# Routed expert rows added into one set of rows instead of two, each scatter behind the landing before it

## Chip, cores and metric

The kernel runs on one core of a Trainium2 chip. The metric is the time of one execution on the device in microseconds (us). Before the change it is 2071.95 us, the median of 3 runs (2071.57 to 2074.09). A smaller time is better.

## The reference

One step of a decoder layer for 1024 prompt tokens and 8 sample tokens, 1032 rows of 1024 floats. Attention and a recurrent branch give x1 (the output of the first layer norm). What matters here is the second half of the layer:

```python
scores = sigmoid(x1 @ w_router)                       # 64 experts
_, e_idx = top_k(scores + router_bias, 6)             # 6 experts for each row
w = take_along_axis(scores, e_idx, axis=1)
w = w / sum(w, axis=-1, keepdims=True) * 2.5
y[e] = (silu(x @ w_gate[e]) * (x @ w_up[e])) @ w_down[e]   # for the rows x that chose e
routed = segment_sum(y * w, row)                      # six addends for each row
ffn = routed + swiglu(x1, w_sh_gate, w_sh_up, w_sh_down)
out = layer_norm(ALPHA * x1 + ffn, ln2_g, ln2_b)
```

Everything is 32-bit float. The layer norm takes mean and variance over the 1024 columns of a row.

## The kernel before

The program is written by hand for each engine: TensorE (matmuls), VectorE, ScalarE, GpSimd and SyncE each have a list of instructions that they run in order, with waits on semaphores between them. A DMA adds 16 to its semaphore when it has landed.

**Blocks.** The rows of an expert are handled in blocks of at most 128. With these inputs there are 65 blocks: one for each of the 64 experts, and one more for an expert with more than 128 rows. The loop takes two blocks a turn, in two halves s = 0 and s = 1 of each buffer; i counts the pairs (0 to 31), and the 65th block is a spare one behind the loop, in half 0.

For pair i and half s the engines do this:

- *GpSimd* (`rows_in`, L3083): four indirect DMAs gather the rows of x1 for a block from DRAM into `xg` (128 rows, a quarter of the columns each).
- *VectorE* (`rows_T`, L2885): transposes them into `xgT` (L2888).
- *TensorE* (`full`, L1654): gate and up matmuls (L1638), transposition of the hidden rows (L926), down matmuls (L1649). An expert's weights (3 MB) come by DMAs from SyncE's queue into six sets of buffers, some pairs ahead (L820, L828).
- *ScalarE and VectorE* (`act_down` L2104, `dve_down` L2896): multiply the result by the weight w of each row and put it into half s of `ysb`. Ahead of that they wait until the scatter of that half in the pair before has landed (semaphore `yd0` or `yd1`). `dve_down` then does `rows_T` for the next pair.
- *GpSimd* (`rows_out`, L3090): one indirect DMA scatters the 128 rows of `ysb` into DRAM and adds them to what is there (`compute_op=ALU.add`).

A row of the output gets six addends from six blocks. Two scatters that add to the same DRAM row must not be in flight together. The kernel therefore has two sets of 1032 accumulated rows in `expert_rows`, at rows `ACC[0]` and `ACC[1]`: half 0 adds to the first, half 1 to the second. The first set starts from ALPHA * x1 plus the shared expert (stored at L860), the second from zeros (nine stores by GpSimd at L3037, with the memset at L3029). Within one set the waits for `yd` ahead of the refill of `ysb` keep the scatters apart.

**Order on GpSimd's queue.** It is written out by hand in `turn` (L3107): scatter 0, four gathers for half 0 of two pairs later, scatter 1, four gathers for half 1. Ahead of each scatter and each group of gathers stands `pause_after` (L3078): a tiny instruction that waits for the one before it. In the last pair both scatters come first, then the gathers (L3128 to L3131). Then comes the spare block.

**The end.** SyncE waits for all landings of half 1 and reads the second set back into SBUF (`other`, L910), then for those of half 0 and reads the first set (`rows1`, L912), in groups of tiles. TensorE adds the two sets into PSUM by matmuls with the identity (`sum_of`, L1706). For each of the nine tiles (eight of 128 rows, one of 8) ScalarE makes the mean in one pass from PSUM (L2154), the sum of squares in a second from SBUF (L2155) and the root (L2156). VectorE applies them in two passes (L2944, L2947), and SyncE stores the tile (L917).

**Early on**, while the x1 rows are made, SyncE checks that the 14 clearing stores of GpSimd have landed (`set_out`, L808); five of these clear the routing table.

Of the kernel before, what the change touches and what calls it, by code (L numbers as in the profile page):

```python
# [21 lines left out]
P = 128  # L22
D = 1024
# [174 lines left out]
def build(nc, a, o, x1_dram, y_dram):  # L198
    ctx = ExitStack()
    with ctx:  # L200
# [274 lines left out]
        ACC = [ACC0, ACC0 + NTOK]  # L475
        x1_quarters = x1_dram.rearrange("t (q c) -> (t q) c", q=4)
        y_rows = y_dram.rearrange("b p d -> (b p) d")[0:ACC0 + 2 * NTOK, :]
        acc_rows = [y_rows[r0:r0 + NTOK, :] for r0 in ACC]
        other = at(12256, NT, D)
# [3 lines left out]
        zeros, unused = at(640, D), at(640 + D, D)  # L483
        assert 640 + 2 * D <= 2768
# [27 lines left out]
        OTHER_IN = {0: (s_xin[0], 128 + 80 + 16), 4: (s_xin[1], 128 + 64 + 32)}  # L512
# [167 lines left out]
        def _(sp):  # L680
# [118 lines left out]
            for m, t in enumerate(TAIL):  # L799
# [51 lines left out]
            for t in range(NT):  # L851
                n = rows_of(t)
                sp.wait_ge(sem("acc_done"), t + 1)
                if t in (4, 6):
                    sp.wait_ge(sem("x1_out"), 16 * (NT + t))
                if t == 4:
                    gate_up_in(5, 5)
                if t == 6:
                    down_in(5, 5)
                sp.dma_start(acc_rows[0][t * P:t * P + n, :], x1tok[0:n, t, :]).then_inc(sem("x1_out"), 16)  # L860
# [47 lines left out]

            sp.wait_ge(sem("yd1"), landed[1])
            rows_back(other, acc_rows[1], OTHER_IN)  # L910
            sp.wait_ge(sem("yd0"), landed[0])
            rows_back(rows1, acc_rows[0], Y_IN)  # L912
            for t in range(NT):
# [3 lines left out]
                sp.dma_start(dst, rows1[0:n, t, :]).then_inc(out_done, 16)  # L917
# [3 lines left out]
        def _(pe):  # L921
# [784 lines left out]
            def sum_of(t, rows, last):  # L1706

                n = rows_of(t)
                for c in range(2):
                    ins = mm(PS[0:n, 2 * (t % 4) + c, :], ident[0:n, 0:n], rows[0:n, t, c * 512:(c + 1) * 512], start=not last, stop=last, skip_group_check=True)  # L1710
                return ins

            pe.wait_ge(*OTHER_IN[0])
            for t in range(4):
                if t == 2:
                    pe.wait_ge(sem("y_ev"), blocks + 2)
                    pe.wait_ge(sem("y_ev2"), blocks + 2)
                sum_of(t, other, False)
            for t in range(NT):
                if t == 4:  # L1720
                    pe.wait_ge(*OTHER_IN[4])
                if t >= 4:
                    pe.wait_ge(sem("centred"), t - 3)
                    sum_of(t, other, False)
# [435 lines left out]
        def _(dve):  # L2160
# [577 lines left out]
            def choose(t):  # L2738
# [13 lines left out]
                if j >= NR:  # L2752
                    dve.wait_ge(sem("held"), 6 + 2 * (j - NR + 1))
# [60 lines left out]
            dve.wait_ge(sem("held"), 6 + 2 * NA + 2)  # L2814
# [136 lines left out]
        def _(pool):  # L2951
# [77 lines left out]
            G.memset(zeros, 0.0).then_inc(sem("held"), 1)  # L3029
            G.memset(unused, 0.0).then_inc(sem("held"), 1)  # L3030
            G.memset(pairs_a.rearrange("p a k c -> p (a k c)"), 0.0).then_inc(sem("held"), 1)
            pool.wait_ge(sem("held"), 5)
            G.memset(unused[:, ::8], SKIP).then_inc(sem("held"), 1)
            pool.wait_ge(sem("held"), 6)
            for t in range(NT):
                n = rows_of(t)
                pool.dma_start(acc_rows[1][t * P:t * P + n, :], zeros[0:n, :]).then_inc(sem("set_out"), 16)  # L3037
# [3 lines left out]
            pool.wait_ge(sem("set_out"), 16 * (NT + 5))  # L3041
            h = 6
# [47 lines left out]
            def rows_out(i, s, step=None):  # L3090
# [4 lines left out]
                pause_after(i * 4 + (s * 2 if step is None else step))  # L3095
                G.indirect_dma_start(out=y_rows, out_offset=bass.IndirectOffsetOnAxis(ap=dsts[:, s:s + 1], axis=0),  # L3096
                                     in_=ysb[:, s, :], in_offset=None,
                                     bounds_check=ACC0 + 2 * NTOK - 1, oob_is_err=False, compute_op=ALU.add).then_inc(sem(f"yd{s}"), 16)

            def rows_after_next(i, s, step=None):  # L3100
# [3 lines left out]
                pause_after(i * 4 + (s * 2 + 1 if step is None else step))  # L3104
                rows_in(s)

            def turn(i):  # L3107
                for s in range(2):
                    rows_out(i, s)
# [77 lines left out]
```

## Time and profile before

| | us |
|---|---|
| median of 3 runs | 2071.95 |
| the profiled execution, its own time | 2069.14 |
| its span, first to last instruction | 2067.2 |
| TensorE busy in it | 2010.5 |
| VectorE busy | 1045.3 |
| ScalarE busy | 588.7 |
| GpSimd busy | 654.3 |
| expert loop, from the first scatter to the last one's issue | 1349.1 to 2023.1 |

The profile is of one execution. PE is TensorE (PEld its loading of weights), DVE is VectorE, ACT ScalarE, POOL GpSimd, SP SyncE; a q behind the name is the engine's sequencer. Times are in us from the start of the span; L3096 is line 3096 of the kernel. In a timeline a row is: start, duration, engine, line, operation, what it writes and reads, shape, count, and in brackets the idle time of the engine ahead of it with what ended it. "DMA to landing" is the time from the issue of a DMA to its last semaphore increment.

### The profile page before, as it was taken

To read this page: it belongs to the slowest core of one execution; us is meant where nothing else is said; L and a number is where in the kernel's file an instruction comes from. 1 tells how busy PE (TensorE), PEld (TensorE's weight loads), DVE (VectorE), ACT (ScalarE), POOL (GpSimd) and SP (SyncE) were. 2 spreads that over 40 slices of the span, in tenths; PEclk is the share of its full clock that TensorE was granted. 3 is DMA by queue.
4 is the path that set the end of the run, shared out by engine and by line. 5 is a ranking of instruction groups with operands and counts; after the bars stand their busy time and mean duration, and the time that the engine had idled before them with its cause. 6 is when DMAs were issued, how large, how long until landed. Compare 5 with 4: busy or idle time off the path is not lost. (4 is left out here: it accounts for less than half of the span.)

```text
span 2067.2 us, 28054 instructions
## 1 busy us (share of the span) xinstructions
PE 2010.5 (97%) x9648; PEld 1254.6 (61%) x9648; DVE 1045.3 (51%) x2002; ACT 588.7 (28%) x1343; POOL 654.3 (32%) x831
## 2 busy tenths in 40 slices
PE   8998999999999999999999999999999999999997
PEld 6454665677788878888885556444444444444442
DVE  4548888753577683354444874332332323232335
ACT  1226777534165551111111120011111111111115
POOL 0005665522000001000000343356565655656552
PEclk9999999999999999999999999999999999999998
DMA  7303000286211114112313326899999999999976
GB/s 228 131 21 114 2 2 2 101 307 269 62 41 36 27 41 170 31 52 82 96 27 140 96 70 251 302 359 360 366 362 362 342 372 348 346 362 364 353 216 248
DMA packets 149080, 385.54 MB, mean 187 GB/s; under 512 B 31819, under 2 KB 89887, under 8 KB 125091
## 3 DMA queue, kind: packets, MB, share of 16 engines
q1 hardware_dynamic: 114395, 290.99, 38.0%
q0 software_dynamic: 32144, 91.68, 15.1%
q10 hardware_dynamic: 2432, 1.41, 0.3%
q8 instruction: 69, 1.13, 0.2%
q14 instruction: 40, 0.33, 0.0%
HBM read 347.22 MB, written 60.55 MB: 197 GB/s over the span
## 5 line engine op out<-in xcount | busy, mean ns | idle before, releaser
L1413 PE MATMUL PS<-arena 128*128 128x258 f32 x2352 | 514.7, 381 | 3.0 <-DVE arena L2653 2.7
L1413 PEld LDWEIGHTS PS<-arena 128*128 128x128 f32 x2352 | 445.6, 190 | 70.2 <-issue 3.1
L1638 PE MATMUL PS<-arena 128*128 128x512 f32 x1040 | 459.3, 594 | 1.5 <-issue 1.5
L1736 ACT ACTIVATE arena<-PS 128x258 f32<-128x258 f32 (+14 forms) x443 | 190.5, 441 | 610.9 <-PE PS L1413 238.1
L1638 PEld LDWEIGHTS PS<-arena 128*128 128x128 f32 x1040 | 192.9, 190 | 241.1 <-issue 233.3
L3086 POOL DMA_INDIRECT arena<-x_rows,tokall x276 | 278.7, 1010 | 97.9 <-issue 69.5
L1649 PE MATMUL PS<-arena 128*128 128x512 f32 x520 | 233.9, 592 | 0.5 <-ACT arena L1736 0.5
L2894 DVE TENSOR_TENSOR arena<-PS,arena 128x256 f32<-128x256 f32 x65 | 27.6, 425 | 341.2 <-ACT arena L2101 341.2
L1649 PEld LDWEIGHTS PS<-arena 128*128 128x128 f32 x520 | 96.4, 191 | 109.2 <-issue 108.6
L2888 DVE STREAM_TRANSPOSE arena<-arena 128x1024 f32<-128x1024 f32 x67 | 135.8, 2028 | 22.3 <-DMA arena<-x_rows,tokall 22.2
L2984 POOL TENSOR_SCALAR arena<-arena 128x384 f32<-128x384 f32 (+3 forms) x192 | 118.8, 636 | 32.6 <-DVE arena L2353 31.0
L3060 POOL COPY arena<-arena 128x6 f32<-128x6 f32 (+1 forms) x6 | 1.2, 192 | 388.9 <-DVE slotall L2765 388.9
L3081 POOL TENSOR_TENSOR pause<-izero 128x1 int32<-128x1 int32 x130 | 56.2, 432 | 208.7 <-DVE arena L2902 206.9
L2101 ACT ACTIVATE arena<-PS 128x256 f32<-128x256 f32 x65 | 25.0, 384 | 319.9 <-PE PS L1638 319.9
L3096 POOL DMA_INDIRECT expert_rows<-arena,dsts x65 | 105.4, 1621 | 23.5 <-issue 22.2
L1566 PE MATMUL PS<-arena 128*128 128x512 f32 x256 | 112.1, 595 | 0.0
L1848 ACT ACTIVATE arena<-PS,arena 128x384 f32<-128x384 f32 (+3 forms) x192 | 104.5, 554 | 13.0 <-DVE arena L2325 9.5
L926 PEld LDWEIGHTS PS<-arena 128*128 128x128 f32 (+6 forms) x488 | 65.1, 158 | 68.4 <-issue 50.4
L1044 PE MATMUL PS<-arena 128*128 128x512 f32 x224 | 103.6, 598 | 0.0
L3029 POOL MEMSET arena<- 128x1024 f32 x1 | 1.0, 952 | 292.3 <-PEq L124 292.3
L2962 POOL DMA_INDIRECT arena<-in_cmp,tokall x32 | 30.7, 960 | 192.3 <-PE PS L1044 160.6
L1093 PE MATMUL PS<-arena 64*128 64x384 f32 (+3 forms) x384 | 81.3, 501 | 10.6 <-ACT arena L1848 7.1
(363 smaller groups left out, 2413.6 us busy)
## 6 DMA issues: line engine op xcount, KB each, us to landing
arena<-in_w_exp_down SPq DMA_DIRECT2D x65, 1024.0 KB, 31.3
arena<-in_w_exp_gate SPq DMA_DIRECT2D x55, 1024.0 KB, 10.8
arena<-in_w_exp_up SPq DMA_DIRECT2D x55, 1024.0 KB, 30.9
arena<-in_w_in SPq DMA_DIRECT2D x33, 512.0 KB, 5.3
arena<-in_w_exp_gate SPq DMA_DIRECT2D x10, 768.0 KB, 10.2
arena<-in_w_exp_up SPq DMA_DIRECT2D x10, 768.0 KB, 23.0
expert_rows<-arena POOLq DMA_DIRECT2D x12, 512.0 KB, 8.8
arena<-in_x_prompt SPq DMA_DIRECT2D x9, 512.0 KB
```

The source lines that it names most:

```text
L1044: return mm(PS[:, bank, :], lhs, rhs, start=i in (0, 1, 3, 4) and k == 0, stop=k == 3, skip_group_check=True)
L1093: ins = mm(PS[:, b + g, 0:n], qrT[GP[g], u["j"], q], kvT[GP[g], col, c0:c0 + n], start=True, stop=True)
L1413: ins = mm(PS[:, bank, 0:QT], lhs[:, l0 + k, :], right[:, r0 + k, c0:c0 + QT], start=first and k == 0, stop=k == kh - 1, skip_group_check= ...
L1566: ins = mm(PS[:, 2 * (m % 2) + c, :], mT[:, k, t * P:(t + 1) * P], wout[:, k, c * 512:(c + 1) * 512], start=k == 0, stop=k == KT - 1)
L1638: ins = mm(PS[:, 2 + s, :].rearrange("p (h n) -> p h n", h=2), xgT[:, s, k, :], chunk(w, k), start=k == 0, stop=k == KT - 1)
L1649: ins = mm(PS[:, 4 + 2 * s + c, :], hT[:, s, k, :], down_w[w][:, k, c * 512:(c + 1) * 512], start=k == 0, stop=k == 1)
L1736: return fn(out, in_, ACT.Copy)
L1848: E.do(fn(probs(u)[:, g, :, :], PS[:, b + g, 0:u["n"] * P].rearrange("p (t c) -> p t c", c=P), ACT.Exp, bias=negm[:, h, kd, u["chunk"], g: ...
L2888: V.transpose(xgT[:, s].rearrange("p k (i b) -> p k i b", b=32), xg[:, s, :].rearrange("p (i a k) -> p k i a", i=4, k=KT)).then_inc(sem("x ...
L2984: ins = G.tensor_scalar(v, v, weight, tot[:, h, kd, g:g + 1], ALU.mult, ALU.mult)
L3086: G.indirect_dma_start(out=xg[:, s, i * 256:(i + 1) * 256], out_offset=None, in_=x1_quarters, in_offset=bass.IndirectOffsetOnAxis(ap=idxs[ ...
L3096: G.indirect_dma_start(out=y_rows, out_offset=bass.IndirectOffsetOnAxis(ap=dsts[:, s:s + 1], axis=0), in_=ysb[:, s, :], in_offset=None, bo ...
```

## The change

The two sets become one: `ACC` holds the same first row twice, so both halves add to the rows that start from ALPHA * x1 plus the shared expert. The zeros and the nine stores that set the second set go.

Since two scatters may now add to the same row, each waits for the landing of the one before it: scatter 1 of pair i for scatter 0 of pair i (`yd0`), scatter 0 of pair i for scatter 1 of pair i - 1 (`yd1`), except the very first. The wait stands on GpSimd ahead of the pause. The last pair runs through the same `turn` as the others, so its scatter 1 stands behind the four gathers of half 0.

At the end only one set is read back, after both semaphores. `sum_of` and all its matmuls go. ScalarE waits for the rows itself and makes both passes from SBUF (`rows1`), with half 0 of `ysb` as the place for results that nobody reads; an extra Sqrt on one column ahead of the tiles loads its function table. VectorE reads `rows1` and writes `finals`, which is stored.

```diff
-        ACC = [ACC0, ACC0 + NTOK]
+        ACC = [ACC0, ACC0]
...
-        other = at(12256, NT, D)
+        finals = at(12256, NT, D)
+        spent = ysb[:, 0, :]
...
@@ SyncE
-                    sp.wait_ge(sem("set_out"), 16 * (NT + 5))
+                    sp.wait_ge(sem("set_out"), 16 * 5)
...
+            sp.wait_ge(sem("yd0"), landed[0])
             sp.wait_ge(sem("yd1"), landed[1])
-            rows_back(other, acc_rows[1], OTHER_IN)
-            sp.wait_ge(sem("yd0"), landed[0])
-            rows_back(rows1, acc_rows[0], Y_IN)
+            rows_back(rows1, acc_rows, Y_IN)
             for t in range(NT):
                 m, n = t, rows_of(t)
                 sp.wait_ge(sem("fin_done"), m + 1)
...
-                sp.dma_start(dst, rows1[0:n, t, :]).then_inc(out_done, 16)
+                sp.dma_start(dst, finals[0:n, t, :]).then_inc(out_done, 16)
@@ TensorE
-            def sum_of(t, rows, last):
...
-            for t in range(NT):
-                if t == 4:
-                    pe.wait_ge(*OTHER_IN[4])
-                if t >= 4:
-                    pe.wait_ge(sem("centred"), t - 3)
-                    sum_of(t, other, False)
-                if t in Y_IN:
-                    pe.wait_ge(*Y_IN[t])
-                E.do(sum_of(t, rows1, True), sem("summed"))
@@ ScalarE
+            E.do(fn(st4[:, 3, 7:8], eps, ACT.Sqrt))
             for t in range(NT):
                 n = rows_of(t)
-                s, w = st4[0:n, t % 4, :], other[0:n, t, :]
-                act.wait_ge(sem("summed"), t + 1)
+                s, x, w = st4[0:n, t % 4, :], rows1[0:n, t, :], spent[0:n, :]
+                if t in Y_IN:
+                    act.wait_ge(*Y_IN[t])
                 if t >= 4:
                     act.wait_ge(sem("fin_done"), t - 3)
-                E.step(fn(w.rearrange("p (a b) -> p a b", a=2), PS[0:n, 2 * (t % 4):2 * (t % 4) + 2, :], ACT.Identity, scale=-1.0 / D, accum_out=s[:, 0:1]), sem("totalled"))
-                E.step(fn(w, w, ACT.Square, bias=s[:, 0:1], scale=-float(D), accum_out=s[:, 1:2]))
+                E.step(fn(w, x, ACT.Identity, scale=-1.0 / D, accum_out=s[:, 0:1]), sem("totalled"))
+                E.step(fn(w, x, ACT.Square, bias=s[:, 0:1], accum_out=s[:, 1:2]))
@@ VectorE
-                s, y = st4[0:n, t % 4, :], rows1[0:n, t, :]
+                s, x, y = st4[0:n, t % 4, :], rows1[0:n, t, :], finals[0:n, t, :]
                 dve.wait_ge(sem("totalled"), t + 1)
-                E.do(stt(y, PS[0:n, 2 * (t % 4):2 * (t % 4) + 2, :].rearrange("p a b -> p (a b)"), s[:, 0:1], lnw[0:n, 2, :], ALU.add, ALU.mult), sem("centred"))
+                E.do(stt(y, x, s[:, 0:1], lnw[0:n, 2, :], ALU.add, ALU.mult))
@@ GpSimd
-            G.memset(zeros, 0.0).then_inc(sem("held"), 1)
...
-            for t in range(NT):
-                n = rows_of(t)
-                pool.dma_start(acc_rows[1][t * P:t * P + n, :], zeros[0:n, :]).then_inc(sem("set_out"), 16)
...
-            def rows_out(i, s, step=None):
+            def rows_out(i, s, first=False):
 
                 pool.wait_ge(sem("y_ev"), i * 2 + s + 3)
                 pool.wait_ge(sem("y_ev2"), i * 2 + s + 3)
                 pool.wait_ge(sem(f"ix{s}"), i * 2 + 3)
-                pause_after(i * 4 + (s * 2 if step is None else step))
+                if s == 1:
+                    pool.wait_ge(sem("yd0"), i * 16 + 16)
+                elif not first:
+                    pool.wait_ge(sem("yd1"), i * 16)
+                pause_after(i * 4 + s * 2)
...
-            turn(0)
-            with pool.Fori(1, NE // 2 - 1) as i:
+            turn(0, True)
+            with pool.Fori(1, NE // 2) as i:
                 turn(i)
-            for s in range(2):
-                rows_out(NE // 2 - 1, s, s)
-            for s in range(2):
-                rows_after_next(NE // 2 - 1, s, 2 + s)
```

## Rows read from the trace of the kernel before

**Rows 1.** The page: busy time, share of the span and instructions of TensorE.

```profile
PE 2010.5 (97%) x9648; PEld 1254.6 (61%) x9648; DVE 1045.3 (51%) x2002; ACT 588.7 (28%) x1343; POOL 654.3 (32%) x831
```

**Rows 2.** Timeline of TensorE: the first gate and up matmuls of two pairs.

```profile
1709.94 10.56 PE L1638 MATMUL PS<-arena 128*128 128x512 f32 x24
...
1731.10 10.46 PE L1638 MATMUL PS<-arena 128*128 128x512 f32 x24
```

**Rows 3.** Scatters: all 65; landing of all, then issued at 1793.35, 1800.68, 1356.51, 2007.03.

```profile
L3096 POOL DMA_INDIRECT expert_rows<-arena,dsts x65: 1561/1623/1642, 1349.1 to 2023.1; - x65
...
DMA to landing us min/median/max: 6.0/10.9/13.2
...
DMA to landing us min/median/max: 10.2/10.2/10.2
...
DMA to landing us min/median/max: 12.5/12.5/12.5
...
DMA to landing us min/median/max: 9.6/9.6/9.6
...
DMA to landing us min/median/max: 6.2/6.2/6.2
```

**Rows 4.** Timeline behind the loop: GpSimd, TensorE and ScalarE.

```profile
2007.03 1.61 POOL L3096 DMA_INDIRECT expert_rows<-arena,dsts  x1 [0.54 <-issue]
...
2034.42 3.70 PE L1710 MATMUL PS<-arena 128*128 128x512 f32 x8 [0.56 <-DMA arena<-expert_rows]
...
2040.34 1.00 ACT L2154 ACTIVATE arena<-PS 128x1024 f32<-128x1024 f32 x1
...
2042.94 1.00 ACT L2154 ACTIVATE arena<-PS 128x1024 f32<-128x1024 f32 x1
```

**Rows 5.** Timeline of GpSimd in the loop: pause, scatter 0, scatter 1, last gather.

```profile
1708.00 0.19 POOL L3081 TENSOR_TENSOR pause<-izero 128x1 int32<-128x1 int32 x1 [6.14 <-DVE arena L2902]
1708.73 1.61 POOL L3096 DMA_INDIRECT expert_rows<-arena,dsts  x1 [0.55 <-issue]
...
1716.29 1.62 POOL L3096 DMA_INDIRECT expert_rows<-arena,dsts  x1 [0.16 <-issue]
...
1722.26 0.99 POOL L3086 DMA_INDIRECT arena<-x_rows,tokall  x1 [0.30 <-issue]
```

**Rows 6.** First half of the loop: busy by engine, granted clock, DMA share, GB/s.

```profile
1349.12:1685.00 335.88, 335.88 (x828) 151.34 (x827) 104.02 (x158) 50.63 (x127) 194.51 (x223) 1.00 1.01 360
```

**Rows 7.** The chain of work that ended last, near the loop's end: start, duration, what.

```profile
1904.24 38.36 DMA arena<-in_w_exp_up
...
1963.97 0.85 issue
1964.82 7.10 PE PS L1638 x16
...
1986.99 10.72 PE PS L1638 x24
```

**Rows 8.** Timeline of VectorE: half a result weighted, and a transposition of half 1.

```profile
1707.03 0.74 DVE L2902 TENSOR_SCALAR arena<-PS,arena 128x512 f32<-128x512 f32 x1
...
1732.26 2.03 DVE L2888 STREAM_TRANSPOSE arena<-arena 128x1024 f32<-128x1024 f32 x1
```

**Rows 9.** Landing of the four gathers issued from 1718.30 to 1722.26.

```profile
DMA to landing us min/median/max: 6.0/7.1/10.0
```

**Rows 10.** The chain of work that ended last, at the end of the span.

```profile
2023.12 7.66 DMA expert_rows<-arena,dsts
...
2060.75 1.11 ACT arena L2154 x2
...
2063.67 1.27 DVE arena L2947
```

**Rows 11.** The tiles' second pass on ScalarE: count, busy, mean ns, idle before.

```profile
L2155 ACT ACTIVATE arena<-arena 128x1024 f32<-128x1024 f32 x8 | 9.2, 1149 | 0.3
```

**Rows 12.** The page: the memset ahead of the clearing stores, and GpSimd's idle time.

```profile
L3029 POOL MEMSET arena<- 128x1024 f32 x1 | 1.0, 952 | 292.3 <-PEq L124 292.3
```

More of the change, by code:

```diff
@@ L474, in build @@
         ACC0 = NE * CHUNKS
-        ACC = [ACC0, ACC0 + NTOK]
+        ACC = [ACC0, ACC0]
         x1_quarters = x1_dram.rearrange("t (q c) -> (t q) c", q=4)
-        y_rows = y_dram.rearrange("b p d -> (b p) d")[0:ACC0 + 2 * NTOK, :]
-        acc_rows = [y_rows[r0:r0 + NTOK, :] for r0 in ACC]
-        other = at(12256, NT, D)
+        y_rows = y_dram.rearrange("b p d -> (b p) d")[0:ACC0 + NTOK, :]
+        acc_rows = y_rows[ACC0:ACC0 + NTOK, :]
+        finals = at(12256, NT, D)
+        spent = ysb[:, 0, :]
         rows1 = at(30784, NT, D)
@@ L482, in build @@
         table_entries = y_dram.rearrange("b p (r c) -> (b p r) c", c=8)[0:ACC0 * P, :]
-        zeros, unused = at(640, D), at(640 + D, D)
-        assert 640 + 2 * D <= 2768
+        unused = at(640, D)
         pgidx = isb("pgidx", [P, BD])
@@ L1705, in _ @@
                                         spare(q, 3)
-            def sum_of(t, rows, last):
-                n = rows_of(t)
[L1709 to L1717, printed above, removed]
-                sum_of(t, other, False)
-            for t in range(NT):
-                if t == 4:
-                    pe.wait_ge(*OTHER_IN[4])
-                if t >= 4:
-                    pe.wait_ge(sem("centred"), t - 3)
-                    sum_of(t, other, False)
-                if t in Y_IN:
-                    pe.wait_ge(*Y_IN[t])
-                E.do(sum_of(t, rows1, True), sem("summed"))
         @block.scalar
@@ L2813, in _ @@
             E.step(tt(posb, PS[:, 6, 0:NR * NE].rearrange("p (t e) -> p t e", e=NE), first_of.unsqueeze(1).broadcast_to([P, NR, NE]), ALU.add))
-            dve.wait_ge(sem("held"), 6 + 2 * NA + 2)
+            dve.wait_ge(sem("held"), 5 + 2 * NA + 2)
             for j in range(NA, NT):
@@ L3028, in _ @@
                 pool.wait_ge(m, 2)
-            G.memset(zeros, 0.0).then_inc(sem("held"), 1)
             G.memset(unused, 0.0).then_inc(sem("held"), 1)
             G.memset(pairs_a.rearrange("p a k c -> p (a k c)"), 0.0).then_inc(sem("held"), 1)
+            pool.wait_ge(sem("held"), 4)
+            G.memset(unused[:, ::8], SKIP).then_inc(sem("held"), 1)
             pool.wait_ge(sem("held"), 5)
-            G.memset(unused[:, ::8], SKIP).then_inc(sem("held"), 1)
-            pool.wait_ge(sem("held"), 6)
-            for t in range(NT):
-                n = rows_of(t)
-                pool.dma_start(acc_rows[1][t * P:t * P + n, :], zeros[0:n, :]).then_inc(sem("set_out"), 16)
             for r in range(0, ACC0, P):
@@ L3040, in _ @@
                 pool.dma_start(table_rows[r:r + n, :], unused[0:n, :]).then_inc(sem("set_out"), 16)
-            pool.wait_ge(sem("set_out"), 16 * (NT + 5))
-            h = 6
+            pool.wait_ge(sem("set_out"), 16 * 5)
+            h = 5
             for j, t in enumerate(TAIL):
@@ L3094, in rows_out, with rows_after_next, turn @@
                 pool.wait_ge(sem(f"ix{s}"), i * 2 + 3)
-                pause_after(i * 4 + (s * 2 if step is None else step))
+                if s == 1:
[3 more added lines that the diff above has]
+                pause_after(i * 4 + s * 2)
                 G.indirect_dma_start(out=y_rows, out_offset=bass.IndirectOffsetOnAxis(ap=dsts[:, s:s + 1], axis=0),
                                      in_=ysb[:, s, :], in_offset=None,
-                                     bounds_check=ACC0 + 2 * NTOK - 1, oob_is_err=False, compute_op=ALU.add).then_inc(sem(f"yd{s}"), 16)
-            def rows_after_next(i, s, step=None):
+                                     bounds_check=ACC0 + NTOK - 1, oob_is_err=False, compute_op=ALU.add).then_inc(sem(f"yd{s}"), 16)
+            def rows_after_next(i, s):
                 pool.wait_ge(sem("xgT_made"), i * 2 + s + 3)
                 pool.wait_ge(sem(f"ix{s}"), i * 2 + 4)
-                pause_after(i * 4 + (s * 2 + 1 if step is None else step))
+                pause_after(i * 4 + s * 2 + 1)
                 rows_in(s)
-            def turn(i):
+            def turn(i, first=False):
                 for s in range(2):
-                    rows_out(i, s)
+                    rows_out(i, s, first=first)
                     rows_after_next(i, s)
```

5 lines of the change are left out of this document (2 added, 3 removed).

## The prediction

> **What bounds the kernel now.** I read the busy times first, then the expert loop on TensorE and GpSimd, the landings of the scatters, and the end. TensorE is busy for 97% of the span [rows 1]: work elsewhere costs nothing until it makes TensorE wait. In the loop a pair of experts takes TensorE 21.2 us, from one start of 24 gate and up matmuls to the next [rows 2]. From the first scatter of pair 0 at 1349.1 to the first scatter of pair 31 at 2007.03 there are 31 pairs and 657.9 us, 21.22 each [rows 3, 4].
>
> The change works on GpSimd's queue. For a pair it issues scatter 0, four gathers, scatter 1, four gathers. Scatter 0 stands at 1708.73, scatter 1 at 1716.29, 7.6 us later, with no wait for a landing between them [rows 5]. From issue to landing the 65 scatters take 6.0 to 13.2 us, median 10.9. A scatter 0 deep in the loop took 10.2; a scatter 1, which follows four gathers closely in the same queue, 12.5; the first scatter after the weights had come, 6.2 [rows 3]. So today both scatters of a pair are in flight together, which two separate sets of rows allow. The 16 DMA engines have no room: their share is 1.01 over the first half of the loop [rows 6], which is where a scatter takes 10 us. The loop's end shows it too: the chain goes through a transfer of up weights, issued at 1904.24 and 38.36 us on its way, and pairs start at 1964.82 and 1986.99, 22.2 apart: DMA alone would give about 22.2 [rows 7].
>
> **The change, part by part.** A difference of 0.2%, some 4 us, is about what a measurement of this kernel can tell from no change.
>
> *The waits on the scatters.* Scatter 1 of a pair now waits until scatter 0 has landed, and the next scatter 0 until scatter 1 has: 64 new waits in one chain that never overlaps itself. One link is a landing plus the way to the next issue. The trace has that way behind another releaser: VectorE's half of the result is done at 1707.77 (1707.03 and 0.74) [rows 8], GpSimd's pause instruction starts at 1708.00 and the scatter at 1708.73 [rows 5]: 0.95 us. For the landing I take 10.2, of a scatter that meets no gathers close ahead. In the new order a scatter goes out 11.15 us after the one before (10.2 and 0.95), some 5 us after the last of the gathers between them, so it resembles today's scatter 0. Two links are 22.3 us, against TensorE's 21.2. The bounds for a landing are 6.2 (no weights in flight; two links of 7.15 cost nothing) and 12.5 (gathers close ahead, for the second link).
>
> Queued behind each new wait on GpSimd are that scatter and four gathers of rows for two pairs later, and TensorE has no reserve against those. Scatter 1 moves from 7.6 to 11.15 us after scatter 0. The last of its gathers is issued 6.0 us behind it (1716.29 to 1722.26) [rows 5], the slowest takes 10.0 to land [rows 9], the transposition 2.0 [rows 8]: 29.2 us after scatter 0. The matmuls that need them begin 29.3 after it: the 24 from 1731.10 are the first block's 16 and the second's first 8, so the second block starts two thirds of 10.46 later, at 1738.1 [rows 2]. What the scatters lose, TensorE then loses too, pair by pair. VectorE and ScalarE already wait for a half's landing before they refill it; the later one comes 21.35 us after scatter 0, the gathers at 27.2, so that old wait does not decide.
>
> Sum of the loop: weights are coming for 29 of the 31 steps; for the last two I leave 21.2, as a scatter then lands in 6.2 [rows 3]. 29 times 22.3 and 2 times 21.2 make 689.1, against 657.9: **31.2 us longer**. TensorE's granted clock is 1.00 in the loop [rows 6], and behind a pause of 0.85 us ahead of 1964.82 the next 16 matmuls took 7.10 us [rows 7], 0.44 each, as many of the 24 in 10.46 do [rows 2]; idle of about 1.1 us a pair is near that, so I set no cost for the clock. Should it fall to half, matmuls would take twice as long for a while, and the forecast would lie in the upper part of its range.
>
> Here a rule of the Trainium skill speaks otherwise. The page "DMA: Bandwidth & Descriptors", section "Anatomy of one DMA — SWDGE (gpsimd) path", fits a DMA from GpSimd as about 2.0 us and its bytes at 436 GB/s. By it these 512 KB would take an estimated 3.2 us, two links 8.3, the loop would lose nothing, and the sum would be the gain at the end alone. The quietest scatter of this trace took 6.0 [rows 3], so the sum goes by the rows.
>
> *Last pair.* Today both its scatters are issued ahead of its eight gathers; now they keep the loop's order. Scatter 1 leaves 7.6 us after scatter 0, as today in the loop (a landing of 6.2 and 0.95 is over by then), and its last gather is done 7.0 later (1716.29 to 1722.26 and 1.0) [rows 5]: 14.6, and the pause brings the final scatter to about 15.5 at the earliest. It leaves 16.1 after scatter 0 today (2007.03 to 2023.12 [rows 4, 10]) since the last block's result is not ready sooner. That result hides the move by 0.6 us; without this cover the shortfall would be paid one for one.
>
> *The end.* Today: final scatter at 2023.12, landed 7.66 later; rows read back; TensorE's sums; ScalarE; VectorE [rows 10]. The 7.66 stands beside 4 MB of the other set being read back, which falls away: 6.2 instead, 1.5 gained. From that landing, 2030.78, to the span's end at 2067.2 it is 36.4 us. Anew: the first tile's rows are there 3.6 after the landing (TensorE starts on them at 2034.42 [rows 4]). Then ScalarE and VectorE set the pace. ScalarE's tiles start 2.60 apart today, at 2040.34 and 2042.94, the first pass reading PSUM in 1.00 [rows 4]. It now reads SBUF: at best 1.00 again, at worst 1.15, as the second pass [rows 11]. I take 1.15, of the same shape, source and engine: 2.75 a tile, 22.0 for eight. VectorE's two passes of 1.27 [rows 10] fit beside it. The last tile takes 4.2 from ScalarE's start to VectorE's end (2060.75 to 2064.94 [rows 10]), the output and the rest 2.3 as today. Together 32.1, so 4.3 saved. TensorE's 36 sums of half a tile go, and ScalarE's function table is loaded before the rows are there. **The end saves 5.8 us.** With 2.60 a tile it is 7.0; with the old landing of 7.66, 4.3.
>
> *Clearing.* GpSimd has nine stores and a memset less, and SyncE's later check asks for five landings, not 14. GpSimd sat idle for 292.3 us before the memset [rows 12], and the loop needs the rows only at 1349.1: nothing. Had another transfer waited behind those stores, it would be a gain of a few microseconds; a loss is excluded, as nothing is added there.
>
> Sum: 31.2 less 5.8, 25.4 longer. The profiled execution had 2069.14 us, 2.8 below the median of 2071.95; I forecast 2094.5 for a profiled execution and 2097 against the median.
>
> **The rivals.** *Hidden chain, faster.* It decides at a landing of 9.65 us, where two links are 21.2. If longer pairs leave the DMA engines idle at the right moments, landings fall below that. For: unloaded they take 6.2, and one early in the loop took 9.6 [rows 3]. Against: DMA alone gives 22.2 a pair [rows 7], so at 22.3 the engines are still all but full. Then the end alone counts: 2071.95 less 5.8, 2066. The skill's fit, named above, would give this one; the trace's landings are far longer.
>
> *Just showing.* Landings settle between 9.65 and 9.9, pairs between 21.2 and 21.7: 2066 to 2080, about 2073, no change that can be told.
>
> *Long second link.* The gathers between the scatters are still in the queue, and scatter 1 keeps its 12.5. Two links are 24.6, the loop 29 times 24.6 and 42.4, 755.8, 97.9 longer: 2164. For: 12.5 is today's row [rows 3]. Against: today it leaves right behind the gathers, after 0.16 us of idle [rows 5], in the new order some 5 us later.
>
> *The forecast's own range.* Landings of 9.9 to 10.9 (the median of all 65), pairs of 21.7 to 23.7: 2080 to 2138.
>
> **How the numbers follow.** Forecast 0.64, long second link 0.12, just showing 0.10 (a third of it above the bound), hidden 0.14. Slower by over 0.2%: 0.64, 0.12 and 0.03, 0.79; within it 0.07; faster 0.14. The range reaches from 2065, to take in the hidden chain, to 2135; it leaves out the long second link and the edges, under 2 in 10.
>
> **What would show each step.** Right: on GpSimd scatter 1 stands about 11 us behind scatter 0, and each scatter just under 1 us behind the landing before it; pairs start about 22.3 apart on TensorE from the first few on, with about 1 us of idle in each; landings have a median near 10.2; ScalarE's tiles at the end follow each other by 2.6 to 2.75 us. Wrong: pairs still 21.2 apart with landings under 9.65 (hidden), or one landing in two above 12 (long link). Should scatters land in 10 us and TensorE keep 21.2 all the same, my claim that it has no reserve against the gathers has failed.

## The result, and the profile after

The changed kernel takes **2087.74 us** (median of 6 runs, 2085.92 to 2089.96), the kernel before on the same chip 2072.12 (6 runs, 2069.42 to 2074.11). The ratio is 1.0074, 95% interval 1.0064 to 1.0085: **15.6 us, or 0.74%, slower**, some four times what a measurement can tell from no change. The forecast was 2097.

The profiled execution took 2089.96 us with a span of 2088.1, where the one of before had 2069.14 and 2067.2, so the two spans are 20.9 apart. That splits at two scatters. The first one starts at 1352.52 (before: 1349.1 [rows 3]), 3.4 later; the 63rd, scatter 0 of pair 31, at 2036.04 (2007.03 [rows 4]), so the loop takes 683.5 instead of 657.9, 25.6 more; from there to the end of the span it is 52.06 instead of 60.17, 8.1 less. The 3.4 lie ahead of everything that the change touches in the loop, and differ from run to run: in the experiments below the first scatter starts anywhere between 1348.4 and 1353.4. The loop and the end are the change: 17.5, near the 15.6 of the medians.

The page of the changed kernel: TensorE's busy time, the chain of work that ended last, and groups of instructions.

```profile
PE 1986.0 (95%) x9576; PEld 1242.4 (59%) x9576; DVE 1042.4 (50%) x2002; ACT 588.9 (28%) x1344; POOL 649.2 (31%) x821
...
DMA 28%; PE 6%; issue 2%; DVE 1%; POOL 1%; POOLq 0%; ACT 0%; DVEq 0%; ACTq 0%
...
L1636 PE MATMUL PS<-arena 128*128 128x512 f32 x1040 | 464.6, 596 | 22.2 <-DVE arena L2865 21.9
...
L2865 DVE STREAM_TRANSPOSE arena<-arena 128x1024 f32<-128x1024 f32 x67 | 135.6, 2025 | 97.0 <-DMA arena<-x_rows,tokall 97.0
...
L3054 POOL TENSOR_TENSOR pause<-izero 128x1 int32<-128x1 int32 x130 | 61.6, 474 | 221.8 <-DMA expert_rows<-arena,dsts 196.5
```

TensorE falls from 97% busy [rows 1] to 95%, and the chain is now one of DMA. The three groups tell the route, read from the bottom: GpSimd's pause instructions sat idle for 196.5 us behind landings of scatters; VectorE's transposition waited 97.0 us for gathered rows; the gate and up matmuls waited 21.9 us for the transposition. In the kernel before, GpSimd waited for no landing of a scatter in the loop, and the transposition 22.2 us in all for rows. ScalarE now waits too, 92.4 us in all, until a half's scatter has landed and it may refill that half, but what TensorE's own idle time ends with is the transposition.

The timeline of GpSimd (start, duration, engine, line, instruction; in brackets the idle time before and what ended it) shows the links:

```profile
1707.78 1.63 POOL L3073 DMA_INDIRECT expert_rows<-arena,dsts  x1 [0.55 <-issue]
...
1718.03 0.19 POOL L3054 TENSOR_TENSOR pause<-izero 128x1 int32<-128x1 int32 x1 [3.29 <-DMA expert_rows<-arena,dsts]
1718.76 1.62 POOL L3073 DMA_INDIRECT expert_rows<-arena,dsts  x1 [0.54 <-issue]
...
1728.27 0.19 POOL L3054 TENSOR_TENSOR pause<-izero 128x1 int32<-128x1 int32 x1 [2.54 <-DMA expert_rows<-arena,dsts]
1729.00 1.61 POOL L3073 DMA_INDIRECT expert_rows<-arena,dsts  x1 [0.54 <-issue]
```

Where scatter 1 stood 7.6 us behind scatter 0 [rows 5], each scatter now stands 10 to 12 behind the one before it, and the pause ahead of it is released by that one's landing. The chain of waits has the landings themselves (start, duration, what):

```profile
1707.78 10.09 DMA expert_rows<-arena,dsts
...
1718.76 9.35 DMA expert_rows<-arena,dsts
```

The first of these lands at 1717.87, 0.89 us ahead of the next issue, the second at 1728.11, again 0.89 ahead. All the scatters of the run, with their landings:

```profile
L3073 POOL DMA_INDIRECT expert_rows<-arena,dsts x65: 1612/1623/1633, 1352.5 to 2052.0; - x65
...
DMA to landing us min/median/max: 4.0/10.2/11.2
```

The median is 10.2 and none reaches the 12.5 that a scatter 1 took before [rows 3]. TensorE's timeline, gate and up matmuls of two pairs and the start of a third:

```profile
1705.58 7.11 PE L1636 MATMUL PS<-arena 128*128 128x512 f32 x16
1713.76 3.67 PE L1636 MATMUL PS<-arena 128*128 128x512 f32 x8 [1.07 <-DVE arena L2865]
...
1728.06 10.56 PE L1636 MATMUL PS<-arena 128*128 128x512 f32 x24
...
1749.21 6.17 PE L1636 MATMUL PS<-arena 128*128 128x512 f32 x14
```

The pair from 1705.58 takes 22.5, with 1.07 us of idle ahead of the second block; the next one 21.15. So it goes by turns: pairs between 21.1 and 23.1, on average 22.2. By stretches of the loop and the end (busy time of the five engines, granted clock, DMA share, GB/s):

```profile
1352.52:1685.00 332.48, 322.70 (x788) 143.28 (x787) 99.05 (x154) 48.48 (x121) 182.59 (x210) 1.00 1.01 356
1685.00:1996.20 311.20, 298.79 (x728) 132.00 (x727) 91.10 (x141) 45.29 (x114) 170.34 (x196) 1.00 0.97 343
1996.20:2036.04 39.84, 39.84 (x100) 18.17 (x99) 11.61 (x18) 5.63 (x14) 24.37 (x29) 1.00 0.57 142
2036.04:2088.10 52.06, 12.34 (x29) 4.95 (x28) 30.89 (x38) 27.42 (x54) 18.09 (x20) 0.66 0.53 179
```

TensorE was busy for all of 335.88 us in the first half [rows 6]; now it idles for 9.8 us there and 12.4 in the second part, at a granted clock of 1.00 throughout. In the third stretch, the last four scatters, it is busy without a gap.

Might the weights' own traffic hold the pairs at 22.2, since the DMA engines are full in both kernels? The two pages have the transfers of up weights (count, size, median us from issue to landing), before and then after:

```profile
arena<-in_w_exp_up SPq DMA_DIRECT2D x55, 1024.0 KB, 30.9
...
arena<-in_w_exp_up SPq DMA_DIRECT2D x55, 1024.0 KB, 15.8
```

They land in half the time now, and TensorE waits for none of them in the changed loop, so the weights do not hold it there. In the kernel before they fell behind instead: a transfer of 1 MB issued at 1344.23 took 7.0 us, one at 1947.93 took 39.0, and the pairs from 1942.64, 1964.82 and 1986.99 each began within 0.1 us of a landing of up weights (the first of these is that of 38.36 us in [rows 7]). Its 21.2 us a pair therefore used up weights fetched ahead. In a much longer loop the two kernels might lie closer together, which no run here shows.

The tail of the chain of waits:

```profile
2052.03 3.96 DMA expert_rows<-arena,dsts
2056.01 4.45 DMA arena<-expert_rows
2060.48 1.16 ACT arena L2131 x2
...
2063.46 1.28 DVE arena L2924
2064.74 1.20 DVE arena L2921
...
2066.10 1.28 DVE arena L2924
```

The last scatter lands after 3.96 instead of 7.66 [rows 10], ScalarE starts 4.5 behind that landing, and VectorE's two passes pace the tiles, 2.64 apart.

### The profile page after: what moved, and what is told of

Its sections match the earlier page's. It is cut to its first block and busy times, and to the rows that moved or that the text cites. A ratio compares the mean times of both kernels' runs of the same rounds, so it can differ in the third digit from the quotient of the medians.

```text
span 2088.1 us, 27961 instructions
## 1 busy us (share of the span) xinstructions
PE 1986.0 (95%) x9576; PEld 1242.4 (59%) x9576; DVE 1042.4 (50%) x2002; ACT 588.9 (28%) x1344; POOL 649.2 (31%) x821
## 5 line engine op out<-in xcount | busy, mean ns | idle before, releaser
L1636 PE MATMUL PS<-arena 128*128 128x512 f32 x1040 | 464.6, 596 | 22.2 <-DVE arena L2865 21.9
L1711 ACT ACTIVATE arena<-PS 128x258 f32<-128x258 f32 (+14 forms) x443 | 190.5, 441 | 643.7 <-PE PS L924 245.6
L3054 POOL TENSOR_TENSOR pause<-izero 128x1 int32<-128x1 int32 x130 | 61.6, 474 | 221.8 <-DMA expert_rows<-arena,dsts 196.5
L2961 POOL TENSOR_SCALAR arena<-arena 128x384 f32<-128x384 f32 (+3 forms) x192 | 119.3, 643 | 33.8 <-DVE arena L2330 32.1
L2084 ACT ACTIVATE arena<-PS,arena 128x512 f32<-128x512 f32 x65 | 44.7, 688 | 164.3 <-DMA expert_rows<-arena,dsts 92.4
## 6 DMA issues: line engine op xcount, KB each, us to landing
arena<-in_w_exp_down SPq DMA_DIRECT2D x65, 1024.0 KB, 16.1
arena<-in_w_exp_up SPq DMA_DIRECT2D x55, 1024.0 KB, 15.8
```

The source lines that it names most:

```text
L1636: ins = mm(PS[:, 2 + s, :].rearrange("p (h n) -> p h n", h=2), xgT[:, s, k, :], chunk(w, k), start=k == 0, stop=k == KT - 1)
L1711: return fn(out, in_, ACT.Copy)
L2961: ins = G.tensor_scalar(v, v, weight, tot[:, h, kd, g:g + 1], ALU.mult, ALU.mult)
```

## The experiments

My theory: the loop's loss comes from the waits alone, through landings that are as long as they are because the weights share the DMA engines; the end's gain is separate; clearing is worth nothing. The rivals: the single set of rows costs something of its own; the landings don't depend on the load; the way from landing to issue, or the order on the queue, matters more than the landing. Runs of before are those on the same chip: 2073.61 (9 runs) beside the waits, the end, the pause and the unrolled loop, 2074.04 (11) beside the gathers, the weights, the clearing and GpSimd's sums, 2073.82 (9) beside the last.

**The waits alone**, in the kernel before, which keeps its two sets and its end:

```diff
 def rows_out(i, s, step=None, first=False):
 ...
+    if s == 1:
+        pool.wait_ge(sem("yd0"), i * 16 + 16)
+    elif not first:
+        pool.wait_ge(sem("yd1"), i * 16)
     pause_after(i * 4 + (s * 2 if step is None else step))
```

> The kernel before, two sets and its own end, with nothing but the waits for the landing before on each scatter. Theory (the chain of scatters alone slows the loop): landings of about 10.2 us, the way to the next issue 0.9, so 22.2 us a pair in place of 21.2; the loop 25 us longer, the end as before, 2072 and 25, so 2094 to 2100 us, slower than the changed kernel by the 8 us that its end saves. Rival (adding both halves into the same rows is what costs, through longer landings on shared rows): with two sets the landings drop below 9.6, pairs stay at 21.2, and the time is about 2072.

Measured: 2098.07 us, ratio 1.0118 (1.0102 to 1.0133). Every scatter, with its landing:

```profile
L3100 POOL DMA_INDIRECT expert_rows<-arena,dsts x65: 1562/1623/1641, 1353.4 to 2053.1; - x65
...
DMA to landing us min/median/max: 6.1/10.2/10.7
```

The loop takes 679.8, a pair 22.1, landings 10.2 as in the changed kernel. So the waits alone carry the loss, and the rival fell, which needed landings under 9.6 with two sets. That both halves add to the same rows of DRAM costs little if anything: the changed kernel's loop is 3.7 us longer than this one, that of the run with the clearing kept (below) 2.8, and from one profile each this can't be told from nothing. Not all of the 24.5 us over the kernel before is the loop's. This run keeps the old last pair, with both scatters ahead of its gathers; its scatter 1 now waits there, the gathers leave later, and the final scatter leaves 19.9 us behind the 63rd instead of 16.1. From the 63rd scatter to the end of the span it is 63.2 us instead of 60.2.

**The end alone**: the changed kernel without the waits, which needs two sets again (the second cleared as before). Only the first is read back, so the output lacks the addends of half 1.

```diff
-    if s == 1:
-        pool.wait_ge(sem("yd0"), i * 16 + 16)
-    elif not first:
-        pool.wait_ge(sem("yd1"), i * 16)
...
-ACC = [ACC0, ACC0]
+ACC = [ACC0, ACC0 + NTOK]
```

> The changed kernel with two sets again (the second cleared as before), no waits between the scatters, and its own short end, which reads back the first set alone: the addends of the blocks of half 1 are left out of the output. Theory: the loop is as before, 657 to 658 us from the first scatter to the first of pair 31, and the end saves 8 us, so 2062 to 2066. Rival (the end saves less when the loop ends early, as the final scatter's landing was shorter for other reasons): the final landing is 6 us or more, and the time 2066 to 2069.

Measured: 2065.5 us, ratio 0.9962 (0.9949 to 0.9976). The chain of waits at the last scatter:

```profile
2024.46 4.51 DMA expert_rows<-arena,dsts
2028.99 3.69 DMA arena<-expert_rows
```

The loop is back at 658.0, with pairs of 21.2; the end saves what it saves in the changed kernel. By the medians 24.5 from the waits and -8.1 from the end make 16.4, against 15.6 measured for both together. That they meet so closely is partly luck: 3.1 of the 24.5 are the old last pair's, which the changed kernel does not have, and without them the two parts make 13.3, so about 2 us stay open.

**Less load on the DMA engines**: the changed kernel, with 2 MB of weights an expert instead of 3 MB in the loop; the matmuls take what the buffers hold, so the output is another.

```diff
-sp.dma_start(piece_at(w, *piece)[:, h, :], rows[:, k0 * DE:k1 * DE]).then_inc(s_set[w], 16)
+m = (k0 + k1) // 2 * DE if less and h else k1 * DE
+sp.dma_start(piece_at(w, *piece)[:, h, 0:m - k0 * DE], rows[:, k0 * DE:m]).then_inc(s_set[w], 16)
```

(and the same for half of the down weights)

> The changed kernel with less weight traffic: in the loop, from the seventh expert on, half of each expert's up weights and half of its down weights are not loaded (2 MB for an expert instead of 3), so those matmuls work on the weights of an earlier expert and the output is not the layer's. All waits and instructions stay. Theory (full DMA engines make a landing 10.2 us): the DMA share falls to about 0.75, landings below 9.0, two links below 20, pairs to TensorE's 21.2 and the time to 2060 to 2066. Rival (10 us is the scatter's own time, whatever else is on the DMA engines): landings stay at 10, pairs at 22.2, the time at 2084 to 2090.

Measured: 2059.68 us, ratio 0.9929 (0.9913 to 0.9944). Its scatters, and then the stretch from 1400 to 1685, as above:

```profile
L3074 POOL DMA_INDIRECT expert_rows<-arena,dsts x65: 1612/1622/1632, 1352.3 to 2023.8; - x65
...
DMA to landing us min/median/max: 4.5/8.4/10.7
```

```profile
1400.00:1685.00 285.00, 285.00 (x703) 128.49 (x702) 87.59 (x131) 42.45 (x106) 164.88 (x191) 1.00 0.90 273
```

Landings fall to 8.4, under the 9.65 at which the prediction let the chain vanish, and it vanishes: pairs of 21.15, TensorE busy for all 285 us. The waits are the same as in the changed kernel. So the waits cost nothing by themselves; they cost what the landing exceeds, and the landing is that long because the weights are under way. I had expected a DMA share of 0.75 and it stayed at 0.90, while the rate fell to 273 GB/s (355 and a share of 1.01 in the changed kernel, in the same stretch): the share says little about how long a scatter has to wait.

**A shorter way from landing to issue**: GpSimd's pause ahead of the wait instead of behind it. The two waits stand in `landing_before`. The loop is unrolled for it, and the unrolled loop alone is the control.

```diff
-    if s == 1:
-        pool.wait_ge(sem("yd0"), i * 16 + 16)
-    elif not first:
-        pool.wait_ge(sem("yd1"), i * 16)
-    pause_after(i * 4 + s * 2)
+    pause_after(i * 4 + s * 2)
+    landing_before(i, s, first)
...
-with pool.Fori(1, NE // 2) as i:
-    turn(i)
+for i in range(1, NE // 2):
+    turn(i)
```

> The changed kernel with the pause ahead of the wait for the landing instead of behind it, in the loop, which for that is written out pair by pair on GpSimd. Theory (two links bound a pair): the way from a landing to the next issue falls from 0.89 to 0.3 to 0.4 us, two links from 22.2 to about 21.2, all of TensorE's pace; about 28 pairs gain 0.9 to 1.0 each, so 2060 to 2066, faster than both kernels. Rival (the landing fills whatever time is left, since fuller DMA engines slow it): landings grow to 10.6 or more, a pair stays near 22 and the time above 2080.

> Control for the one before: the changed kernel with GpSimd's loop written out pair by pair, the order of wait and pause as in the changed kernel. Theory: the way from landing to issue loses only the register arithmetic, at most 0.15 us a link, so a pair is 21.9 to 22.2 and the time 2079 to 2088. Rival (fetching the longer program slows GpSimd): the way grows past 0.9 and the time past 2090.

Measured: 2084.23 us, ratio 1.0055 (1.0041 to 1.0069), and the control 2090.51, 1.0086 (1.0071 to 1.0102). GpSimd's timeline with the pause first:

```profile
1708.67 0.20 POOL L3054 TENSOR_TENSOR pause<-izero 128x1 int32<-128x1 int32 x1
1712.92 1.62 POOL L3081 DMA_INDIRECT expert_rows<-arena,dsts  x1 [4.05 <-DMA expert_rows<-arena,dsts]
```

The chain of waits there, and then that of the control:

```profile
1701.69 10.45 DMA expert_rows<-arena,dsts
...
1712.92 9.76 DMA expert_rows<-arena,dsts
```

```profile
1705.91 10.49 DMA expert_rows<-arena,dsts
...
1717.38 9.72 DMA expert_rows<-arena,dsts
```

This missed the 2060 to 2066 that I expected. I had taken the pause for most of the way; but with the pause long done (1708.87) the way from a landing (1712.14) to the scatter at 1712.92 is still 0.78 us. In the control it is 0.98 (1716.40 to 1717.38), in the changed kernel 0.89. The 0.2 between the first two is the pause's own duration, and two of them would make 0.38 a pair, 11 us over 29 pairs. The loops differ by 6.2 (679.2 and 685.4) and the medians by 6.3, so the direction holds, but only 3.8 of the 6.2 lie in the 29 pairs (22.07 us each with the pause first, 22.20 in the control), a third of the 11. Over 27 of them the way is 0.4 us shorter a pair, and the two landings together 0.2 longer, 20.4 instead of 20.2: part of what the way gives back the landings take. The rival that I had named forecast a pair near 22 and a time above 2080, and both came; its landings of 10.6 did not (median 10.2). What is left of the way stands between the end of the wait and the start of the scatter, where the pause no longer is.

The control missed as well. I had expected a way shorter than 0.89 and 2079 to 2088; the way is 0.98 and the time 2090.51, as its rival had it (past 0.9 and past 2090). Its interval overlaps that of the changed kernel, so whether unrolling costs time is open, and that the longer program is the reason was not tested.

**Longer links**: all eight gathers of a pair between scatter 0 and scatter 1.

```diff
-for s in range(2):
-    rows_out(i, s, first=first)
-    rows_after_next(i, s)
+rows_out(i, 0, first, 0)
+rows_after_next(i, 0, 1)
+rows_after_next(i, 1, 2)
+rows_out(i, 1, first, 3)
```

> The changed kernel with the gathers of half 1 issued ahead of scatter 1, so ahead of its wait, instead of behind it: scatter 0, eight gathers, wait, scatter 1. Theory (the chain of landings bounds the loop, and a landing counts what stands ahead in the same queue): eight gathers stand between scatter 0 and scatter 1; the second landing grows to 13 to 15 us, the first stays near 10, so 25 to 27 us a pair and 2160 to 2220 us. Rival (what costs is only that the gathers of half 1 leave 3.5 us later than before, and TensorE waits for them): with the gathers out of the wait's way pairs return to 21.2 and the time to 2062 to 2068.

Measured: 2150.65 us, ratio 1.0373 (1.0356 to 1.0389). GpSimd's timeline, and then the landings that the trace could match, all of scatters 1:

```profile
1704.72 1.63 POOL L3073 DMA_INDIRECT expert_rows<-arena,dsts  x1 [0.16 <-issue]
1715.51 0.18 POOL L3054 TENSOR_TENSOR pause<-izero 128x1 int32<-128x1 int32 x1 [9.17 <-DMA expert_rows<-arena,dsts]
1716.24 1.58 POOL L3073 DMA_INDIRECT expert_rows<-arena,dsts  x1 [0.55 <-issue]
...
1727.54 1.00 POOL L3059 DMA_INDIRECT arena<-x_rows,tokall  x1 [0.30 <-issue]
...
1728.93 1.63 POOL L3073 DMA_INDIRECT expert_rows<-arena,dsts  x1 [0.17 <-issue]
```

```profile
DMA to landing us min/median/max: 6.2/10.8/11.3
```

The scatter at 1716.24 is followed by the next 12.7 later, behind eight gathers that GpSimd issues one after another; the landing is hidden behind them. The other link (1704.72 to 1716.24) is a landing and the way, 11.5. Together 24.2 a pair, a little under the 25 to 27 that I expected, and TensorE follows; the time is under the 2160 expected as well. The length comes from the issue of eight gathers and not, as I had thought, from a landing of 13 to 15. It also bears on why a scatter 1 took 12.5 in the kernel before: here a scatter 1 leaves 0.17 us behind a gather, with eight of them close ahead, and takes 10.8. With no weights under way, in the last four pairs, such scatters took 6.2 to 6.5, no longer than others (6.0 to 6.3 in the kernel before and the changed one). So the gathers alone do not make it 12.5, and the other scatter in flight is the likelier reason. It is not shown: the loop here was also less loaded (323 GB/s and a DMA share of 0.95 from 1400 to 1990, where the kernel before had 356 and 1.00), and less load alone shortened landings to 8.4 above.

**Clearing kept**: the changed kernel with the memset and the nine stores of zeros, to rows that nobody reads.

```diff
+G.memset(zeros, 0.0).then_inc(sem("held"), 1)
...
+for t in range(NT):
+    n = rows_of(t)
+    pool.dma_start(other_rows[t * P:t * P + n, :], zeros[0:n, :]).then_inc(sem("set_out"), 16)
```

> The changed kernel with the memset and the nine stores of zeros kept, into rows that nobody reads, and with the old wait for all of them. Theory (they lie where nobody waits): no difference from the changed kernel, 2085 to 2091. Rival (they hold up weights early on): some 2 to 5 us more, 2090 to 2095.

Measured: 2085.98 us, ratio 1.006 (1.0047 to 1.0074), an interval that overlaps the changed kernel's. Clearing costs nothing that can be told: with it kept the time is, if anything, lower.

**Can the end's gain be had without the waits?** Two sets need a sum somewhere. First GpSimd, in SBUF:

```diff
+G.tensor_tensor(rows1[0:n, t, :], rows1[0:n, t, :], other[0:n, t, :], ALU.add).then_inc(sem("summed"), 1)
```

> A version meant to keep both gains: two sets and no waits between scatters, as before the change; at the end both sets are read back, the second early, and GpSimd, idle by then, adds them in SBUF tile by tile, ahead of ScalarE's and VectorE's short passes. Theory: the loop as before; the final landing 7 to 8 us again, since the second set is read beside it, and a first sum of 1.6 to 2.2 us on GpSimd, so 4 to 6 us more than the version that read the first set alone: 2069 to 2072, faster than both kernels by a little. Rival (GpSimd's sums are slower than the 2.6 us of a tile): the end is paced by GpSimd, at 3.5 us a tile 2077 or more.

Measured: 2084.17 us, ratio 1.0053 (1.0039 to 1.0067): a miss. GpSimd's sums (line, engine, operation, count; ns min/median/max; first and last start), and then VectorE's timeline:

```profile
L3123 POOL TENSOR_TENSOR arena<-arena x9: 2333/3324/3328, 2038.7 to 2063.0; 128x1024 f32<-128x1024 f32 x8, 8x1024 f32<-8x1024 f32 x1
```

```profile
2047.66 3.36 DVE L2924 SCALAR_TENSOR_TENSOR arena<-arena 128x1024 f32<-128x1024 f32 x1
...
2051.13 3.18 DVE L2927 SCALAR_TENSOR_TENSOR arena<-arena 128x1024 f32<-128x1024 f32 x1
...
2054.23 3.36 DVE L2924 SCALAR_TENSOR_TENSOR arena<-arena 128x1024 f32<-128x1024 f32 x1
...
2067.37 1.27 DVE L2924 SCALAR_TENSOR_TENSOR arena<-arena 128x1024 f32<-128x1024 f32 x1
```

The loop is as before (658.0). Behind it GpSimd and VectorE hold each other up: the first sum, with VectorE idle, takes 2.33 us and later ones 3.32, and VectorE's passes take 3.2 to 3.4 us until the sums are over at about 2065, then 1.28 again. The Trainium skill, page "SBUF — State Buffer", section "Who interferes with whom", has that a VectorE instruction with two inputs from SBUF contends with a GpSimd instruction that reads SBUF. This trace agrees, at 3.2 to 3.4 us against 1.28. A tile needs one sum and two passes, so VectorE sets the pace, with 6.57 us a tile (2047.66 to 2054.23) while GpSimd is done in 3.3. The rival had the time right (2077 or more) but not the engine that paces.

Then the DMA engines: the second set is read back as soon as it has landed, and the first is added onto it in SBUF by DMAs from GpSimd.

```diff
+pool.dma_start(rows1[:, m:top, :], acc_rows[m * P:top * P, :].rearrange("(t p) d -> p t d", p=P), accum_op=ALU.add).then_inc(s, 16)
```

> Two sets of sums and no waits in the loop, as in the kernel before; the second set is read into SBUF as soon as its last scatter has landed, and the first set is added onto it by five DMAs that GpSimd issues with an add, after which the end is the changed kernel's (ScalarE and VectorE read SBUF; no engine sums). Theory (the change lost its time to the links alone, and the end's gain can be had without them): the loop takes 658 us as in the kernel before; the end costs what it did with one set read back, plus what an adding read lands later than a plain one: between nothing and the 1.7 us by which an unloaded scatter's 6.2 lies above the plain read's 4.45, and 1.6 us more of issue on GpSimd. The run with that end took 2065.5, so 2065 to 2069, some 3 to 7 us below the kernel before. Rival (an add in a DMA costs the DMA engines so much that it paces the end): two scatters in flight landed 10.2 to 12.4 us each, some 5.5 us for 512 KB, so nine tiles would take 50 us where the passes take 24: 2088 to 2095, slower than both.

Measured: 2082.03 us, ratio 1.0039 (1.0025 to 1.0052): slower than before, between theory and rival. ScalarE's timeline, first pass of every second tile:

```profile
2045.25 1.06 ACT L2136 ACTIVATE arena<-arena 128x1024 f32<-128x1024 f32 x1 [16.52 <-DMA arena<-expert_rows]
...
2052.68 1.06 ACT L2136 ACTIVATE arena<-arena 128x1024 f32<-128x1024 f32 x1 [2.04 <-DMA arena<-expert_rows]
...
2059.30 1.06 ACT L2136 ACTIVATE arena<-arena 128x1024 f32<-128x1024 f32 x1 [1.23 <-DMA arena<-expert_rows]
...
2067.29 1.06 ACT L2136 ACTIVATE arena<-arena 128x1024 f32<-128x1024 f32 x1 [2.60 <-DMA arena<-expert_rows]
```

Adding reads come 6.6 to 8.0 us for two tiles, slower than the passes' 5.3 but faster than the rival's 11. The final scatter landed at 2034.32 (2026.59 and 7.73), and the adding reads could start only at 2039.43, when all of the second set was there: 5 us more. No version here beats the kernel before with a whole result. Of the sums of two sets that were tried, the one on TensorE, which has no other work at the end, costs least.

## Why the prediction was right, and where it was off

**The links were the bound, as forecast.** 10.2 for a landing was taken from one scatter 0 and is the median of all 65 now (10.3 for scatters 0 deep in the loop, 10.1 for scatters 1). The way was taken as 0.95 from another releaser, and is 0.89. Two links were to be 22.3 us, and from the first scatter to the 59th (1996.21) it is 643.7 over 29 pairs: 22.20. That 0.1 makes 3.0 us of the loop.

**TensorE "has no reserve": off by 2.6 us.** Its first four pairs still took 21.2 (starts from 1332.8 to 1417.4) while scatters 0, at 1352.52, 1374.91 and 1397.16, were 22.3 apart already, and the last four scatters of the loop (59th to 63rd) took 39.83, less than the 42.4 that I had left at TensorE's pace: the chain had fallen 2.6 us behind TensorE's results and caught up as the weights ended. The route was the forecast one, scatter, gathers, transposition, matmuls, but it began with a little slack and lost pair by pair only behind that. With the 3.0 above, the loop cost 25.6 and not 31.2. So the sign that pairs would be 22.3 apart from the first few on, with about 1 us of idle in each, came as an average and from the fifth pair on. TensorE's granted clock stayed at 1.00 in the loop, with an idle of 0.8 us a pair (9.8 and 12.4 over 29).

**The last pair held.** The final scatter leaves 16.0 behind the 63rd (2036.04 to 2052.03), as before. The pause ahead of it waited 0.94 us for VectorE's result, so the result hid the moved step, by a little more than the 0.6 forecast. Where nothing hid such a step, in the waits alone with the old last pair, the final scatter left 3.8 us later.

**The end saved 8.1 and not 5.8.** The mis-sized term is the final landing: 3.96 measured, 6.2 forecast. The 6.2 was a whole block's scatter with no weights about; the spare block holds only what one expert has beyond 128 rows. The DMA packets show it: GpSimd's queue in the time of the scatter from 2043.38 and in that of the final one (packets, MB, share):

```profile
q0 software_dynamic: 283, 0.42, 48.8%
...
q0 software_dynamic: 192, 0.02, 5.8%
```

Five packets of 4096 bytes, the size of one row, in the final one stand against 103. The old 7.66 was for those same five rows, beside the other set being read back: that term of the sum was right in its reason, and its gain is 3.7 and not 1.5. From that landing to the end the sum was right at 32.1, by two errors that cancel: the first rows came after 4.5 (forecast 3.6), and the tiles followed each other 2.64 apart (forecast 2.75), paced by VectorE as much as by ScalarE.

**Clearing:** nothing, as forecast and as the run with it kept shows.

**Sum:** loop 31.2 forecast, 25.6 measured; end -5.8 and -8.1; together 25.4 and 17.5, and 15.6 by the medians. Both errors went the same way.

**The rivals.** "Just showing" needed pairs of 21.2 to 21.7 and fell with 22.2. The hidden chain needed landings under 9.65. They came neither by longer pairs nor by themselves, only when a third of the weights was taken away. The Trainium skill's fit, page "DMA: Bandwidth & Descriptors", section "Anatomy of one DMA — SWDGE (gpsimd) path", gives an estimated 3.2 us for 512 KB. Scatters of at most that took 10.2 here under load and 6.2 without it, so the trace differs, and the measurement decides. The long second link fell with a maximum of 11.2; its reason, gathers close ahead, is weakened but not refuted by the run that has eight of them there and 10.8.

## What to carry to other kernels

A wait that makes two transfers take turns costs their landing times under the load of that stage, so price it with a landing from the same stretch of the trace, add nearly 1 us for the way from a landing to the next issue, and compare the sum with the stage's period. The landing is not fixed: less traffic shortened it to 8.4, and where the way was cut by 0.4 us a pair, the landings took back 0.2. Where the sum exceeds the period by one part in twenty, most of the excess showed in the time: 29 times 1 us, less a lead of 2.6 us that the bounding engine had. A gain behind the loop can be sure and real, and still not pay for 1 us lost in each of thirty turns.

## What the runs showed of the hardware that was not expected

- The way from a landing to the issue of a scatter waiting for it is 0.78 us even with nothing else between, and 0.89 to 0.98 with a pause instruction of 0.19 in it.
- Two scatters in flight at once took 10.3 and 12.4 us (medians of scatters 0 and 1 deep in the loop of the kernel before); one at a time 10.3 and 10.1 in the changed kernel. The first was no slower for its company. The second also had gathers close ahead, so its 2.3 us are not shown to be the company's alone.
- A scatter of five rows took 3.96 us where one of 103 rows took 6.22, both with no weights under way.
- As the loop of the kernel before went on, transfers of 1 MB of up weights took from 7.0 to 39 us, though the DMA share stood near 1.0 all along; with pairs 1 us longer their median was 15.8.
- GpSimd's sum of two 128x1024 tiles in SBUF took 2.33 us alone and 3.32 beside VectorE's passes, and stretched those from 1.28 to between 3.2 and 3.4.
- Reads that add onto SBUF from GpSimd's queue came 6.6 to 8.0 us for every two tiles of 512 KB.
